# Ten row buffers instead of twelve, 24 compression weight chunks kept for both blocks, and the first block's queries of heads 4 to 7 moved

**Profile.** How to read it: one execution, slowest core, us unless ns; L and a number is a source line. 1 busy time by engine, 2 the same in 40 slices (tenths; PEclk the granted TensorE clock), 3 DMA queues, 4 the chain that set the end, 5 groups by cost and what they waited for, 6 DMA issues and landing times.

```text
span 1939.7 us, 19736 instructions
## 1 busy us (share of the span) xinstructions
PE 1605.5 (83%) x5128; PEld 773.1 (40%) x5128; DVE 1356.5 (70%) x3708; ACT 395.0 (20%) x1214; POOL 1147.4 (59%) x1085
## 2 busy tenths in 40 slices
PE   8998599999786777899888578999988677777776
PEld 3544534454352533444335243444434352222222
DVE  1431477879777776787866767796887687777754
ACT  2421211322120121131212011132212112111111
POOL 2000277556567776565666777664666677777774
PEclk9999899999997889999998889999998898999998
DMA  9656699999999999999999999999999999999997
GB/s 364 239 198 229 270 414 411 408 412 411 407 399 382 391 411 403 403 409 411 411 405 381 407 373 411 410 405 402 393 411 411 396 349 407 400 409 409 409 409 285
DMA packets 211879, 740.24 MB, mean 382 GB/s; under 512 B 21816, under 2 KB 34724, under 8 KB 211768
## 3 DMA queue, kind: packets, MB, share of 16 engines
q0 software_dynamic: 147984, 537.42, 70.2%
q1 hardware_dynamic: 63784, 201.56, 27.0%
HBM read 737.86 MB, written 1.05 MB: 381 GB/s over the span
## 4 chain that ended last, share of the span: by engine, by line
PE 36%; DMA 31%; DVE 13%; issue 11%; POOL 7%; ACT 2%; POOLq 0%; SPq 0%; DVEq 0%; ACTq 0%
DMA rows<-in_peer_v_dram,gidx 27%; PE acc L856 14%; PE pmm L570 11%; POOL rows L1177 7%; PE pmm L834 5%; DVE rows L1568 4%; DMA rows<-in_peer_u_dram,gidx 2%; DVE x L1594 1%; DMA wring<-in_w_in_dram 1%; PE pmm L606 1%; PE psc L630 1%; DMA wring<-in_peer_w_q_dram 1%; PE ppo L654 1%; PE ppo L645 1%; PE paux L558 1%
## 5 line engine op out<-in xcount | busy, mean ns | idle before, releaser
L856 PE MATMUL acc<-rows,diag 128*128 128x512 f32 x1552 | 811.5, 651 | 265.6 <-DMA rows<-in_peer_v_dram,gidx 243.4
L1177 POOL DMA_INDIRECT rows<-in_peer_u_dram,gidx x512 | 549.2, 1073 | 392.7 <-issue 122.2
L1177 POOL DMA_INDIRECT rows<-in_peer_v_dram,gidx x512 | 572.4, 1118 | 191.9 <-issue 134.0
L856 PEld LDWEIGHTS acc<-rows,diag 128*128 128x128 f32 x1552 | 288.4, 202 | 692.6 <-DMA rows<-in_peer_v_dram,gidx 411.2
L1568 DVE CUSTOM_DVE_ANT_0 rows<-rows,hn 128x1024 f32<-128x1024 f32 x388 | 473.5, 1222 | 114.5 <-DMA rows<-in_peer_u_dram,gidx 107.1
L570 PE MATMUL pmm<-wring,hT 128*128 128x512 f32 x1024 | 498.3, 606 | 10.8 <-DMA wring<-in_w_in_dram 6.8
L570 PEld LDWEIGHTS pmm<-wring,hT 128*128 128x128 f32 x1024 | 188.4, 195 | 206.5 <-issue 186.3
L1568 DVE CUSTOM_DVE_ANT_0 rows<-rows,pmm 128x1024 f32<-128x1024 f32 x124 | 151.2, 1220 | 66.5 <-DMA rows<-in_peer_u_dram,gidx 64.6
L1130 ACT ACTIVATE diag<-ident,wv 128x128 f32<-128x128 f32 x388 | 144.4, 393 | 171.3 <-DVE wv L1587 152.2
L1594 DVE SCALAR_TENSOR_TENSOR x<-rows,wv,x 128x1024 f32<-128x1024 f32 x124 | 159.2, 1284 | 20.8 <-DMA rows<-in_peer_v_dram,gidx 20.5
L834 PEld LDWEIGHTS pmm<-hT,wring 128*128 128x128 f32 x1024 | 128.8, 202 | 37.1 <-issue 20.5
(11 more groups left out here) (253 smaller groups left out, 1204.6 us busy)
## 6 DMA issues: line engine op xcount, KB each, us to landing
wring<-in_w_in_dram SPq DMA_DIRECT2D x96, 1024.0 KB, 9.6
wring<-in_peer_w_q_dram SPq DMA_DIRECT2D x32, 1024.0 KB, 9.9
wring<-in_w_in_dram SPq DMA_DIRECT2D x16, 1040.0 KB, 9.7
wring<-in_w_out_dram SPq DMA_DIRECT2D x16, 1024.0 KB, 9.2
wring<-in_nsa_w_v_dram SPq DMA_DIRECT2D x8, 1024.0 KB, 31.1
rows<-in_peer_u_dram,gidx POOLq DMA_INDIRECT x512, 11.3
rows<-in_peer_v_dram,gidx POOLq DMA_INDIRECT x512, 11.6
w1k<-in_nsa_w_k_dram SPq DMA_DIRECT2D x2, 2048.0 KB, 22.6
```

The source lines that it names most:

```text
L856: last = mmul(acc[:, half, :], diag[:, m % NDIAG, :], rows[:, n % ROWS, 512 * half:512 * half + 512], start=first, stop=True, skip_group_c ...
L1177: nc.gpsimd.indirect_dma_start(out=rows[:, n % ROWS, :], out_offset=None, in_=table.rearrange("l e d -> (l e) d"), in_offset=bass.Indirect ...
```

**Timings so far.**

- time, median of 3 runs: 1939.41 us (1935.23 to 1941.46)
- profiled execution: time / span: 1941.52 us / 1939.7 us
- busy: TensorE 83%, VectorE 70%, GpSimd 59%, ScalarE 20%
- moved by DMA: 740.24 MB, mean 382 GB/s
- share of the DMA engines: gathers 70.2%, weights and the rest of the hardware queue 27.0%
- chain that ended last: TensorE 36%, DMA 31%, VectorE 13%, issue 11%, GpSimd 7%

**Reference program.**

```python
def nsa_attention(...):                                   # branch D of the mixer
    def compress(kv, pe, w1, w2):
        ...
        return jax.nn.gelu(flat @ w1) @ w2                # w1: 2048 x 256
    kc = compress(k_cmp, pe_k, w1_k, w2_k)
    vc = compress(v_cmp, pe_v, w1_v, w2_v)
...
def peer_ffn(x, w_q, sub_keys, u, v):                     # u, v: 16384 x 1024 in each layer
    def block(xb):                                        # 128 tokens
        q = (xb @ w_q).reshape(128, 8, 2, 128)
        s = jnp.einsum('thpd,pnd->thpn', q, sub_keys)
        ...                                               # top 16 of 16 x 16 candidates: expert (128, 8, 16)
        act = jax.nn.gelu(jnp.einsum('td,thkd->thk', xb, u[expert]))
        return jnp.einsum('thk,thkd->td', g * act, v[expert])
for l in range(2):
    x = x + mixer(rms_norm(x, norm1_g[l]))
    x = x + peer_ffn(rms_norm(x, norm2_g[l]), peer_w_q[l], peer_sub_keys[l], peer_u[l], peer_v[l])
return rms_norm(x, final_g)
```

**Change tried.** The row ring has 10 buffers, and `u` is gathered 4 rows ahead of its dot. The 8 KB per partition that this gives hold the first 8 of the 16 chunks of `w1_v` beside the 16 of `w1_k`, once per layer; only the other 8 chunks still go through the weight ring in each block, so each block has one weight load fewer. The mixer of step 1 starts 8 ticks after its base instead of 10 before it, and in step 0 the queries of heads 4 to 7 come 20 ticks later. Two small loads of gains at the start are issued by ScalarE instead of SyncE, and ScalarE takes one square root of a constant after the last row's weights are through.

```diff
@@ -31,9 +31,9 @@
 UNITS = STEPS * PH
 NDIAG = 4
 GROUP = 4
-ROWS = 12
+ROWS = 10
 DVE_ROWS = (2, 5, 8, 11, 14)
-LEAD = 6
+LEAD = 4
 SUM_AT = 12
 GELU_C, GELU_S = 0.044715, 0.7978845608028654
 
@@ -95,10 +95,10 @@
 
 WSLOTS = 5
 SLOT_W = 2 * 1040
-L_SMALL, L_CMP, L_OUT, L_Q = 0, 16, 34, 38
-L_GATE = (12, 19, 24, 29)
-L_BR = (18, 23, 28, 33)
-LOADS = 46
+L_SMALL, L_CMP, L_OUT, L_Q = 0, 16, 33, 37
+L_GATE = (12, 18, 23, 28)
+L_BR = (17, 22, 27, 32)
+LOADS = 45
 
 
 TICKS = 256
@@ -166,14 +166,19 @@
 T_NORM2 = TK["x"] + 2
 FIRST = TK["q"][0][15] + 1 - TICKS
 SECOND = TK["q"][1][15] + 1 - TICKS
-EARLY = 10
+LATE, LATE_Q = 8, 20
+assert TK["q"][7][15] + LATE_Q < TICKS + TK["hT0"] + LATE - 1
 assert TK["out"][-1] < T_NORM2 and T_NORM2 + 5 < TK["q"][0][0] and TK["q"][0][15] < TICKS - 64 + KEYS_AT
-assert TK["q"][3][15] < 242 and TK["q"][7][15] < TICKS + TK["gain1"] - EARLY
+assert TK["q"][3][15] < 242 and TK["q"][7][15] + LATE < TICKS + TK["gain1"] and TK["q"][0][15] + LATE < TICKS - 64 + KEYS_AT
 assert H0 + HP * (HEADS - 1) + 10 <= TK["mT"]
 
 
 def first_tick(s):
-    return TICKS * (s - 1) - (EARLY if s == 1 else 0)
+    return TICKS * (s - 1) + (LATE if s == 1 else 0)
+
+
+def query_ticks(s, hd):
+    return [t + (LATE_Q if s == 0 and hd >= 4 else 0) for t in TK["q"][hd]]
 
 
 class Lane:
@@ -212,7 +217,7 @@
         hn = sb("hn", [P, 2, D])
         hT = sb("hT", [P, KC, P])
         rows = sb("rows", [P, ROWS, D])
-        w1k = sb("w1k", [P, 16, CMP_HID])
+        w1k = sb("w1k", [P, 24, CMP_HID])
         diag = sb("diag", [P, NDIAG, P])
         wring = sb("wring", [P, WSLOTS, SLOT_W])
 
@@ -431,8 +436,6 @@
                 eng.wait_ge(ex_full, s + 1)
             elif n in L_BR:
                 eng.wait_ge(pmm_full, JOBS * s + J_GATE + 4 * L_BR.index(n) + 4)
-            elif n == L_CMP:
-                eng.wait_ge(cmp_used, 2 * s + 2)
             elif n < L_GATE[1]:
                 eng.wait_ge(aux_full, AUX[s]["cmp_raw"] + 1)
             else:
@@ -497,8 +500,6 @@
 
                 sp.dma_start(x[:, 0, :], xr[:, 0, :]).then_inc(x_landed[0], 16)
                 sp.dma_start(ident[:, :], c_ident).then_inc(s_ident, 16)
-                sp.dma_start(rawg[:, :], gains[0].rearrange("(k c) -> k c", c=P)).then_inc(n_landed, 16)
-                sp.dma_start(rawg2[:, :], norm2_g[0].rearrange("(k c) -> k c", c=P)).then_inc(n_landed, 16)
                 for s in range(STEPS):
                     l = s // NB
                     if s and s % NB == 0:
@@ -513,16 +514,16 @@
                     chunk(s, L_SMALL + 4, w_in, D)
                     if s % NB == 0:
                         if l:
-                            sp.wait_ge(cmp_used, 2 * NB * l - 1)
-                        sp.dma_start(w1k[:, :, :], nsa_w1_k[l].rearrange("(k p) c -> p k c", p=P)).then_inc(k_landed, 16)
+                            sp.wait_ge(cmp_used, NB * l)
+                        sp.dma_start(w1k[:, 0:16, :], nsa_w1_k[l].rearrange("(k p) c -> p k c", p=P)).then_inc(k_landed, 16)
+                        sp.dma_start(w1k[:, 16:24, :],
+                                     nsa_w1_v[l].rearrange("(k p) c -> p k c", p=P)[:, 0:8, :]).then_inc(k_landed, 16)
                     chunk(s, L_SMALL + 8, w_in, 2 * D, SLOT_W // 2)
                     for i in range(4):
                         chunk(s, L_GATE[i], w_in, SMALL + BRANCH_GATE[i] * D)
                         if i == 0:
-                            for q in range(2):
-                                n = L_CMP + q
-                                load(s, n, slot(LOADS * s + n)[:, 0:2048].rearrange("p (k c) -> p k c", k=8),
-                                     nsa_w1_v[l].rearrange("(k p) c -> p k c", p=P)[:, 8 * q:8 * q + 8, :])
+                            load(s, L_CMP, slot(LOADS * s + L_CMP)[:, 0:2048].rearrange("p (k c) -> p k c", k=8),
+                                 nsa_w1_v[l].rearrange("(k p) c -> p k c", p=P)[:, 8:16, :])
                         v, ks = ((w_br_lru, 2), (w_br_fox, 2), (w_br_dil, 1), (w_br_nsa, 2))[i]
                         load(s, L_BR[i], pair_of(s, L_BR[i])[:, 0:ks, :], v[l].rearrange("(k p) c -> p k c", p=P))
                     if s == 0:
@@ -682,18 +683,19 @@
                             for k in range(16):
                                 if k % 4 == 0:
                                     yield C0 + 4 * t + k // 4
-                                if t == 0:
-                                    if k == 0:
-                                        pe.wait_ge(k_landed, 16 * (l + 1))
-                                    w = w1k[:, 8 * (k // 8):8 * (k // 8) + 8, :]
+                                c = 2 * t + k // 8
+                                if c < 3:
+                                    if c == 0 and k == 0:
+                                        pe.wait_ge(k_landed, 32 * (l + 1))
+                                    w = w1k[:, 8 * c:8 * c + 8, :]
                                 else:
                                     if k % 8 == 0:
-                                        landed(pe, s, L_CMP + k // 8)
-                                    w = slot(LOADS * s + L_CMP + k // 8)[:, 0:2048].rearrange("p (k c) -> p k c", k=8)
+                                        landed(pe, s, L_CMP)
+                                    w = slot(LOADS * s + L_CMP)[:, 0:2048].rearrange("p (k c) -> p k c", k=8)
                                 r = 32 * (k % CG)
                                 last = mmul(paux[r:r + n, t * CMP_HID:(t + 1) * CMP_HID], cin[:, t, k, 0:n], w[:, k % 8, :],
                                             start=(k < CG), stop=(k >= 16 - CG), skip_group_check=True)
-                                if (t, k) in ((0, 15), (1, 7)):
+                                if (t, k) == (1, 7):
                                     last.then_inc(cmp_used, 1)
                         last.then_inc(aux_full, 1)
                         yield C1 + 2
@@ -821,7 +823,7 @@
                         for a in range(PK):
                             for k in range(KC):
                                 n = 8 * a + k
-                                yield TK["q"][hd][n]
+                                yield query_ticks(s, hd)[n]
                                 j = J_Q + hd
                                 if n == 0:
                                     if hd == 0:
@@ -876,6 +878,8 @@
             def _(act):
                 A = nc.scalar.activation
                 steps = [0]
+                act.dma_start(rawg[:, :], gains[0].rearrange("(k c) -> k c", c=P)).then_inc(n_landed, 16)
+                act.dma_start(rawg2[:, :], norm2_g[0].rearrange("(k c) -> k c", c=P)).then_inc(n_landed, 16)
 
                 def chain(ins):
                     steps[0] += 1
@@ -1105,7 +1109,7 @@
                     act.wait_ge(pmm_dve, dve_jobs(JOBS * s + J_OUT + 1))
                     deviation(s, b, 0)
                     for hd in range(PH):
-                        yield TK["q"][hd][15]
+                        yield query_ticks(s, hd)[15]
                         j = J_Q + hd
                         act.wait_ge(pmm_full, JOBS * s + j + 1)
                         A(qT[:, hd, :, :], pmm[:, j % 2, 0:256].rearrange("p (a t) -> p a t", a=PK), ACT.Copy).then_inc(pmm_act, 1)
@@ -1147,6 +1151,8 @@
                         diagonal(n)
                     if -1 <= g < UNITS - 1 and j == 5:
                         softmax_exp(g + 1)
+                    if tick == TICKS * STEPS + 2:
+                        chain(A(stat[:, 3:4], eps[:, :], ACT.Sqrt))
                     for lane in lanes:
                         lane.to(tick)
                     if tick == TICKS * (STEPS - 1) + 3:
```

**After the run.** New time over old: 1.0117, so slower.

The changed kernel takes 1962.42 us (median; 1957.21 to 1966.26) against 1940.43 us for the kernel before in the same comparison: a ratio of 1.0117, 95% interval 1.0103 to 1.0131. It is 22 us slower, where 10 us faster was forecast, and outside the range of 1918 to 1946 us.

The account below looks back on a forecast made before the run. From about 240 us full DMA engines set the pace, so bytes and idle DMA time count. 1939.4 - 5.1 (bytes) - 5.1 (hole) - 1.3 (table load) + 2 (dips) = 1929.9 us; predicted 1930, range 1918 to 1946 us.

Parts of the forecast that it names:

- the price of the shorter lead: u gathered 4 rows ahead, not 6: landing latency shrinks, full stretches stay full; 2 us allowed over the kernel for deeper dips.
- the strongest way to be slower: Shorter lead doubles the dip loss in all three mixed steps: +26 us against -11.5, 1954 us; slower by over 0.3%: 0.16.
- The bytes: Second block of each layer: 8 chunks of w1_v no longer loaded, 2 x 1.05 MB, 5.1 us saved at 411 GB/s.
- The hole at the start: DMA at 202 GB/s from 230 to 240 us; later queries and next mixer let dots and gathers go on, saving 5.1 us.
- The table load at the end: The square root's 1.28 us table load, in the chain at the end, moves off it, saving 1.3 us.

**Why the prediction was wrong.**

**The main cause.** The smaller ring of row buffers and the shorter lead starve the DMA engines, above all in the mixed stages, where experts and mixer share the core. With only the ring cut from 12 to 10 and the lead from 6 to 4 the kernel took 1971.9 us against 1940.2 us, +31.8 us; the rest of the change gives back about 9.5 us of that, which leaves the +22 us measured. The lead alone, on 12 buffers, cost 16.6 us, and the two buffers the other 15.2 us. With the ring and lead alone the rate of the mixed stages (240 to 1640 us) fell from 401 to 394 GB/s, which is 1400 x 7/411 = 24 us.

**The step that failed: the price of the shorter lead.** The prediction held that a `u` gather's 11.3 us to landing was mostly queueing and would shrink with fewer gathers in flight, so that full stretches stay full, and allowed 2 us for deeper dips. The first half agrees with the trace: the median fell to 9.0 us. The conclusion was wrong, and the 2 us stood where 31.8 us were measured. The gathers that wait in the queue are also the store of work which keeps the DMA engines busy while other engines are late. In the mixed stages VectorE's dots, each of which lets a `v` gather go, stand between pieces of the mixer and of the top-16 search.

Here is such a place, first in the kernel before: windows, and then GpSimd's next gather with its idle time before it.

```profile
325.00:330.00 5.00, 5.00 (x28) 3.47 (x27) 4.67 (x15) 2.81 (x13) 3.98 (x4) 1.00 1.03 411
330.00:335.00 5.00, 5.00 (x16) 2.37 (x15) 4.73 (x16) 1.45 (x3) 2.90 (x3) 1.00 1.03 408
335.00:340.00 5.00, 2.86 (x8) 1.06 (x7) 4.69 (x15) 0.87 (x3) 3.76 (x4) 1.00 1.03 409
340.00:345.00 5.00, 5.00 (x22) 2.99 (x21) 4.79 (x11) 0.95 (x3) 0.00 (x0) 1.00 1.02 412
```

```profile
345.40 0.94 POOL L1177 DMA_INDIRECT rows<-in_peer_u_dram,gidx  x1 [5.71 <-DVE x L1594]
```

The same with only the ring cut to 10 and the lead to 4, which is about 5 us later in its work here:

```profile
325.00:330.00 5.00, 5.00 (x13) 2.14 (x12) 4.71 (x12) 1.20 (x4) 4.20 (x3) 1.00 0.96 351
330.00:335.00 5.00, 5.00 (x28) 3.46 (x27) 4.68 (x14) 3.36 (x12) 3.55 (x5) 1.00 0.82 292
335.00:340.00 5.00, 5.00 (x16) 2.38 (x15) 4.69 (x20) 0.60 (x1) 2.08 (x4) 1.00 0.92 300
```

```profile
338.66 0.97 POOL L1177 DMA_INDIRECT rows<-in_peer_u_dram,gidx  x1 [2.31 <-DVE x L1594]
```

VectorE is busy about 4.7 of every 5 us in both. In the kernel before, GpSimd then waits 5.71 us for a free buffer and issues nothing from 340 to 345 us, and the DMA engines still move 412 GB/s. With the smaller ring they are down to 292 GB/s between 330 and 335 us, before GpSimd's wait of 2.31 us, which ends at 338.66 us, has begun.

In the changed kernel dots waited 226 us for `u` rows between 300 and 1590 us, against 99 us before (216 us with the ring and lead alone), and the rate of the mixed stages fell from 401 to 393 GB/s over 1400 us, which is 27 us. The same ring in the last stage, where no mixer makes VectorE late, loses little: 405 against 407 GB/s between 1660 and 1880 us. So what fell short is the stock for hold-ups, and not a steady round trip. In the mixed stages of the kernel before about 7.3 gathers were out on average, with the small ring alone 5.6, an estimate from counts and median times to landing. Whether the buffers' late release by TensorE's adds has a share in the loss stays open. That VectorE's adds are not what counts is shown: with them one row earlier the small ring took 1971.8 us, as without.

**How the size was missed.** The allowance was taken from one window, 1000 to 1200 us, as if only existing dips could deepen, and by 2 us in all. With the ring and lead alone that dip fell from 393 to 384 GB/s, 200 x 9/411 = 4.4 us in this one window, and stretches without a dip opened too: 398 GB/s from 400 to 500 us, 411 before. A full stretch doesn't show how near it is to running dry. Against 411 GB/s the mixed stages lost 1400 x 10/411 = 34 us before and 1400 x 17/411 = 58 us with the small ring alone. The forecast had named a doubling of this loss by the shorter lead as the strongest way to be slower, at 26 us; that is close to what happened, but all ways to be slower together had been given a chance of 0.16.

Not every dip of the changed kernel is the ring's. From 615 to 620 us it moves 221 GB/s, and a kernel with 12 buffers and lead 6, but with the moved queries and mixer, 252 there; with the ring and lead alone it is 384, and 387 in the kernel before. So this dip comes with the moved work, and the ring only deepens it. The window in the changed kernel, and in the one with 12 buffers and the moved work:

```profile
615.00:620.00 5.00, 4.15 (x17) 2.31 (x16) 4.72 (x9) 1.25 (x4) 3.55 (x5) 1.00 0.69 221
```

```profile
615.00:620.00 5.00, 4.14 (x16) 2.30 (x15) 4.79 (x11) 1.25 (x4) 3.83 (x4) 1.00 0.83 252
```

The Trainium skill, in "Perfetto Trace Analysis", section "Optimization Strategy", says that gaps that repeat on the engine that should be saturated can mean too few buffers. This case agrees in that taking two buffers and two rows of lead opened gaps in the DMA stream and cost 31.8 us; but the gaps come unevenly, with hold-ups.

**The bytes: right.** Keeping half of the `w1_v` chunks took away 2.10 MB, forecast at 5.1 us. The changed kernel with its queries and mixer at their old ticks, which keeps the two small edits on ScalarE, took 1967.7 us, against 1971.9 us for the small ring alone: 4.2 us, which fits the forecast, though the intervals of the two overlap.

**The hole at the start: filled as forecast, worth 5.3 us with the small ring and nothing with the large one.** The forecast put 5.1 us on moving the queries and the next mixer later. (Its 16.3 us of TensorE's waiting are the load's time from issue to landing, in which TensorE ran too, 2.45 us of it between 210 and 220 us.) The stretch from 230 to 240 us, in which the DMA engines ran at 202 GB/s while ScalarE and VectorE stood behind the queries, runs at 410 GB/s after. On the ring of 10 the move was worth 5.3 us (1967.7 to 1962.4 us, a rough size, as the intervals of the two touch), of which the rate between 200 and 250 us, 312 to 344 GB/s, gives 50 x 32/411 = 3.9 us. Against the kernel before, the changed kernel gains less in these 50 us: 325 to 344 GB/s, 2.3 us (from 200 to 210 us it is 96 GB/s where it was 173, and from 240 to 250 us 394 where it was 419). On 12 buffers the moved queries and mixer with the two small edits were worth nothing that can be measured (ratio 0.9996, 0.9982 to 1.0011). Its one profile shows 2.6 us gained between 200 and 250 us, and lost again soon after: from 400 to 500 us it moves 385 GB/s where the kernel before moves 411, which is 6.3 us, with TensorE busy 98.5 us of 100 instead of 93.4; from 640 to 1640 us both move 400 GB/s. But a kernel with 12 buffers that moved only VectorE's adds has 384 GB/s from 400 to 500 us too, so one profile each doesn't settle it, and why the move gave nothing on 12 stays open.

**The table load at the end: mostly not a gain.** The 1.28 us load was forecast off the path. In the changed kernel it ends at 1946.73 us, and 0.21 us of square root follow it, while the last weights are ready at 1945.82 us; the last diagonals, and TensorE's last 12 matmuls behind them, wait for both. What is saved later is 1.28 us, what is paid here is 1.12 us (1945.85 to 1946.97), so that 0.2 us is left. With 12 buffers and the same edit the load was hidden, since TensorE ran its last 20 matmuls in 10.56 us both with and without it. The Trainium skill, in "ScalarE: Activation LUTs", section "What ACT_TABLE_LOAD costs", gives about 1283 ns for a load, and the 1.28 us in the trace of before agrees.

**What to carry to other kernels.**

Where a stream of transfers sets the pace and other engines release it, price a buffer by what it covers when those engines are late, not by whether the full stretches cover their round trip: here two buffers and two rows of lead were worth 31.8 us, and the 2.1 MB bought with them about 4 us. Before trading buffers for bytes, run the smaller ring alone; it is a change of two constants. Compare a suspicious place with a kernel that has only one of the edits, before it is put down to the other. A booked wait ("GpSimd waits for VectorE's add, 210 us") names the last of several signals. Moving that one, as here by taking VectorE's adds one row earlier, can change the booking (to 21 us) and not the time (1971.9 and 1971.8 us).

**What the runs showed of the hardware.**

The gathers and weight loads together moved about 411 GB/s in full stretches (411 GB/s from 400 to 500 us in the kernel before). In the mixed stages a gather of 0.52 MB landed about 13 us after its issue with 12 buffers and lead 6, and about 10 us with 10 buffers and lead 4, where the rate was 401 and 394 GB/s. With the larger ring the DMA engines stayed full, 412 GB/s, through 5.71 us in which no gather was issued. The Trainium skill, in "DMA: Bandwidth & Descriptors", section "Specifications", gives about 358 GB/s as the HBM limit of one core, as half of a stack's 716 GB/s. Here a single core ran and moved 411 GB/s, so this share did not bind it; the measurement decides.
